# Stick-breaking logs as two fp32r parts, and a reordered last attention stage with more of it on GpSimd

**Profiler page.** How to read it: one execution, slowest core, us unless ns; L and a number is a source line. 1 busy time by engine, 2 the same in 40 slices (tenths; PEclk the granted TensorE clock), 3 DMA queues, 4 the chain that set the end, 5 groups by cost and what they waited for, 6 DMA issues and landing times.

```text
span 1630.0 us, 25806 instructions
## 1 busy us (share of the span) xinstructions
PE 1602.3 (98%) x11133; PEld 1459.2 (90%) x11133; DVE 938.7 (58%) x1174; ACT 768.0 (47%) x994; POOL 147.5 (9%) x174
## 2 busy tenths in 40 slices
PE   8999999999999999999999999999999998899999
PEld 7989999988899998899999889999999997689998
DVE  5866555567665556545565555555655558565554
ACT  5655434365553444443446664433533445554432
POOL 2241000022310000200000010000100003510000
PEclk9999999999999999999999999999999999999999
DMA  8534655643365554555544445555555553256562
GB/s 304 149 104 157 197 190 181 188 150 128 96 202 182 187 193 138 189 186 193 182 155 156 131 138 194 184 182 181 174 188 181 183 179 104 80 180 192 185 190 80
DMA packets 205659, 274.33 MB, mean 168 GB/s; under 512 B 13940, under 2 KB 172746, under 8 KB 205546
## 3 DMA queue, kind: packets, MB, share of 16 engines
q1 hardware_dynamic: 205406, 272.64, 52.1%
q10 hardware_dynamic: 140, 0.04, 0.0%
HBM read 271.53 MB, written 1.13 MB: 167 GB/s over the span
## 4 chain that ended last, share of the span: by engine, by line
PE 91%; ACT 3%; DVE 3%; POOL 1%; issue 1%; DMA 0%; SPq 0%; ACTq 0%; DVEq 0%
PE ps L654 28%; PE ps L656 28%; PE ps L655 28%; PE ps L845 1%; PE ps L855 1%; DVE w_lo L1546 1%; DVE work L2074 1%; PE ps L875 1%; PE ps L1035 1%; ACT junk L1208 1%; ACT hT_hi L1199 1%; ACT work L1458 1%; ACT w_hi L1190 0%; DVE w_lo L1542 0%; ACT w_hi L1187 0%
## 5 line engine op out<-in xcount | busy, mean ns | idle before, releaser
L1546 DVE TENSOR_TENSOR w_lo<-raw,w_hi 128x2048 fp32r<-128x2048 f32 (+1 forms) x203 | 467.0, 2301 | 431.7 <-ACT w_hi L1190 431.3
L654 PE MATMUL ps<-hT_hi,w_hi 128*128 128x256 f32 x2432 | 695.7, 286 | 2.3 <-DVE w_lo L1542 1.0
L656 PE MATMUL ps<-hT_hi,w_lo 128*128 128x256 f32 x2432 | 688.5, 283 | 0.0
L655 PE MATMUL ps<-hT_lo,w_hi 128*128 128x256 f32 x2432 | 688.4, 283 | 0.0
L1190 ACT ACTIVATE w_hi<-raw 128x2048 fp32r<-128x2048 f32 (+1 forms) x203 | 387.5, 1909 | 399.5 <-PE ps L656 398.4
L654 PEld LDWEIGHTS ps<-hT_hi,w_hi 128*128 128x128 f32 x2432 | 466.3, 192 | 9.2 <-issue 2.4
L655 PEld LDWEIGHTS ps<-hT_lo,w_hi 128*128 128x128 f32 x2432 | 466.3, 192 | 3.8 <-issue 0.5
L656 PEld LDWEIGHTS ps<-hT_hi,w_lo 128*128 128x128 f32 x2432 | 466.3, 192 | 0.0
L654 PE MATMUL ps<-w_hi,ffT 128*128 128x512 f32 x576 | 229.1, 398 | 0.0
L655 PE MATMUL ps<-w_lo,ffT 128*128 128x512 f32 x576 | 227.5, 395 | 0.0
L656 PE MATMUL ps<-w_hi,ffT 128*128 128x512 f32 x576 | 227.4, 395 | 0.0
(11 more groups left out here) (195 smaller groups left out, 1267.1 us busy)
## 6 DMA issues: line engine op xcount, KB each, us to landing
raw<-in_ffn_w_gate_up SPq DMA_DIRECT2D x176, 512.0 KB, 4.8
raw<-in_ffn_w_down SPq DMA_DIRECT2D x44, 1024.0 KB, 4.9
raw<-in_w_gate SPq DMA_DIRECT2D x44, 512.0 KB, 4.0
raw<-in_w_up SPq DMA_DIRECT2D x44, 512.0 KB, 5.1
raw<-in_w_down SPq DMA_DIRECT2D x22, 1024.0 KB, 4.9
raw<-in_w_in SPq DMA_DIRECT2D x18, 1024.0 KB, 5.6
raw<-in_sb_w_in SPq DMA_DIRECT2D x12, 1024.0 KB, 5.1
raw<-in_w_o SPq DMA_DIRECT2D x16, 512.0 KB, 4.4
```

Of the source, the lines that this page charges most:

```text
L654: e.matmul(o, a_hi, b_hi, start=start, stop=False)
L655: e.matmul(o, a_hi, b_lo, start=False, stop=False)
L656: return e.matmul(o, a_lo, b_hi, start=False, stop=stop)
L1546: e.tensor_tensor(lo, r, hi.bitcast(F32), ALU.subtract).then_inc(*lo_split.inc(n))
```

**Starting point.**

| item | value |
|---|---|
| profiled execution: time, span | 1631.8 us, 1630.0 us |
| PE, DVE, ACT, POOL busy | 98%, 58%, 47%, 9% |
| sliding attention, 1352 to 1434 us: PE, DVE, ACT, POOL busy | 71.21, 55.47, 43.22, 34.87 us of 82 |
| of these, 1380 to 1390 us: PE busy, granted clock | 7.13 us, 0.66 |
| stick-breaking, 860 to 964 us: PE busy | 103.74 us of 104 |
| longest wait of PE at L1034 for the logs | 0.2 us |
| POOL: power of 128x8 (L2281) | 1659 ns |
| POOL: scaling of 128x256 and of 128x128 (L2290) | 1092 ns, 599 ns |
| DVE: 128x768 of the logs (L1963) | 0.94 us |
| ACT: 128x768 exponential (L1406) | 0.81 us |

**Reference program.**

```python
# stick_breaking_attention, one block of 128 queries
z = jnp.einsum('bhtd,bhsd->bhts', qb, kb).astype(jnp.float32) * scale
log_beta = jax.nn.log_sigmoid(z)
log_keep = jnp.where(causal, log_beta - z, 0.0)
later = lax.cumsum(log_keep, axis=3, reverse=True) - log_keep
weights = jnp.where(causal, jnp.exp(log_beta + later), 0.0)
outs.append(jnp.einsum('bhts,bhsd->bhtd', weights.astype(vb.dtype), vb))
...
# sliding_window_attention
q = rms_norm_2(q, q_gain)
k = rms_norm_2(k, k_gain)
q = apply_partial_rope(q, cos[:, :, None, None, :], sin[:, :, None, None, :])
k = apply_partial_rope(k, cos[:, :, None, :], sin[:, :, None, :])
...
scores = jnp.einsum('bntkgd,bnskd->bnkgts', qb, k_band).astype(jnp.float32) * (HEAD_DIM ** -0.5)
scores = jnp.where(mask[None, :, None, None], scores, -jnp.inf)
m = jnp.maximum(jnp.max(scores, axis=-1, keepdims=True), sink)
p = jnp.exp(scores - m)
probs = p / (jnp.sum(p, axis=-1, keepdims=True) + jnp.exp(sink - m))
o = jnp.einsum('bnkgts,bnskd->bntkgd', probs.astype(v_band.dtype), v_band)
return o.reshape(b, s, SW_Q_HEADS * HEAD_DIM) @ w_out
```

**Patch.** In stick-breaking, pairs 0 to 4 have their logs written as a high and a low fp32r part (ScalarE copy, VectorE subtraction), and the products with triangle and ones run on each part. Pairs 5 to 7 keep float32. The steps are placed anew. In the sliding stage, the exponentials become a step of their own behind a half split, the left halves' turns go to the sums' bank, the scaling is one GpSimd operation for each half with a signal for each, and GpSimd takes over the head factors, the last sum of the rotation and the sinks. The `mix` tile is dropped and what it held moves to other tiles; two copies of the first layers wait for two small stores. The core of the diff:

```diff
-        sw_probsT = mix.rearrange("p t d -> p (t d)")[:, 0:1536].rearrange("p (b k s) -> p b k s", b=2, k=2)
+        sw_probsT = proj[:, 0, 1536:3072].rearrange("p (b k s) -> p b k s", b=2, k=2)
...
+        logs_hi, logs_lo = (logs[:, 768 * k:768 * k + 768].rearrange("p (h s) -> p h s", h=2) for k in range(2))
+        later_r, ones_r = logs[:, 1536:1536 + P], logs[:, 1536 + P:1536 + 2 * P]
+        IN_PARTS = (0, 1, 2, 3, 4)
...
-            places = {"value": (10, 11, 17, 18, 24, 24, 28, 29), "mixed": (10, 12, 18, 19, 25, 25, 28, 29),
-                      "abs": (5, 5, 13, 13, 19, 19, 24, 25), "ln": (6, 6, 14, 14, 20, 20, 25, 25),
-                      "keep": (6, 7, 14, 15, 20, 21, 25, 26), "later": (8, 9, 15, 16, 21, 22, 26, 27),
-                      "weigh": (9, 10, 16, 17, 22, 23, 27, 28), "cap": (9, 10, 16, 17, 22, 23, 27, 28),
+            places = {"value": (11, 12, 18, 20, 24, 24, 28, 29), "mixed": (11, 13, 19, 21, 25, 25, 28, 29),
+                      "abs": (5, 5, 13, 13, 19, 19, 24, 25), "ln": (5, 5, 14, 14, 20, 20, 25, 25),
+                      "keep": (6, 6, 14, 14, 20, 20, 25, 26), "part": (6, 9, 14, 16, 20), "later": (9, 10, 16, 17, 22, 22, 26, 27),
+                      "weigh": (10, 11, 17, 18, 23, 23, 27, 28), "cap": (10, 11, 17, 18, 23, 23, 27, 28),
                       "score": (4, 4, 12, 12, 18, 18, 23, 24)}
-            for kind in ("mixed", "abs", "ln", "keep", "later", "weigh", "cap", "score", "value"):
+            for kind in ("mixed", "abs", "ln", "keep", "part", "later", "weigh", "cap", "score", "value"):
...
-            out = [p[0], p[1], ("heads", 0, 0), ("heads", 0, 1), ("v_out",), ("hi", 2), ("k_norm",), p[2], ("heads", 1, 0),
-                   ("lo", 2), ("k_scale",), ("hi", 3), p[3], ("k_turn",), ("heads", 1, 1), ("lo", 3), ("q_norm", 1),
-                   p[4], ("q_turn", 1), ("heads", 2, 0), ("hi", 4), p[5], ("q_scale", 1), ("score", 0), ("heads", 2, 1),
-                   ("lo", 4), p[6], ("q_turn", 2), ("scale", 0), ("score", 1), ("heads", 3, 0), ("q_norm", 2),
-                   p[7], ("scale", 1), ("q_scale", 2), ("score", 2), ("heads", 3, 1), ("hi", 5, 0), ("q_norm", 3),
-                   ("turn", 0, 1), ("lo", 5, 0),
-                   p[8], ("turn", 0, 0), ("q_turn", 3), ("heads", 4, 0), ("scale", 2), ("score", 3), ("hi", 5, 1),
-                   ("turn", 1, 1), ("lo", 5, 1),
-                   p[9], ("turn", 1, 0), ("heads", 4, 1), ("value", 0), ("hi", 6, 0), ("q_scale", 3), ("scale", 3),
-                   ("lo", 6, 0), ("score", 4), ("q_turn", 4), ("q_norm", 4)]
+            out = [p[0], p[1], ("heads", 0, 0), ("heads", 0, 1), ("v_out",), ("hi", 2), ("k_norm",), ("lo", 2), p[2], ("k_scale",),
+                   ("heads", 1, 0), ("hi", 3), p[3], ("k_turn",), ("heads", 1, 1), ("q_norm", 1), ("lo", 3),
+                   p[4], ("q_turn", 1), ("heads", 2, 0), ("hi", 4), p[5], ("score", 0), ("heads", 2, 1), ("q_norm", 2),
+                   ("exp", 0), ("lo", 4), p[6], ("q_turn", 2), ("heads", 3, 0), ("scale", 0), ("score", 1), ("hi", 5, 0),
+                   p[7], ("exp", 1), ("heads", 3, 1), ("score", 2), ("scale", 1), ("lo", 5, 0), ("q_norm", 3), ("hi", 5, 1),
+                   ("turn", 0, 1), ("exp", 2),
+                   p[8], ("turn", 0, 0), ("q_turn", 3), ("heads", 4, 0), ("score", 3), ("lo", 5, 1), ("scale", 2),
+                   ("turn", 1, 1), ("hi", 6, 0), ("exp", 3),
+                   p[9], ("turn", 1, 0), ("heads", 4, 1), ("q_norm", 4), ("score", 4), ("value", 0), ("scale", 3), ("lo", 6, 0),
+                   ("q_turn", 4)]
             for u in range(2, 8):
                 halves_ = (6 + (u - 1) // 2, (u - 1) % 2)
-                out += [("turn", u, 1), ("out", u - 2, 0), ("turn", u, 0), ("value", u - 1), ("hi", *halves_), ("out", u - 2, 1)]
+                out += [("turn", u, 1), ("value", u - 1), ("out", u - 2, 0), ("hi", *halves_)]
                 if u + 2 < 8:
-                    out.append(("scale", u + 2))
-                if u == 2:
-                    out.append(("q_scale", 4))
-                out.append(("lo", *halves_))
+                    out += [("exp", u + 2), ("scale", u + 2)]
+                out += [("turn", u, 0), ("lo", *halves_), ("out", u - 2, 1)]
                 if u + 3 < 8:
                     out.append(("score", u + 3))
-            return out + [("value", 7), ("hi", 9, 1), ("lo", 9, 1), ("out", 6, 0), ("out", 6, 1)]
+            return out + [("out", 6, 0), ("value", 7), ("hi", 9, 1), ("lo", 9, 1), ("out", 6, 1)]
...
-                w.wait_ge(sb_keep, (p, "masked"))
+                w.wait_ge(sb_keep, (p, "lo" if p in IN_PARTS else "masked"))
                 for k in range(2):
                     b = b0 + k
+                    if p in IN_PARTS:
+                        for part in (logs_hi, logs_lo):
+                            e.matmul(ps[:, b, P:S], ones_r, part[:, k, S:384], start=False, stop=False, skip_group_check=True)
+                        for part in (logs_hi, logs_lo):
+                            last = e.matmul(ps[:, b, 0:384], later_r, part[:, k, :], start=False, stop=part is logs_lo,
+                                            skip_group_check=True)
+                        continue
...
             def slide_turn(u, t):
 
                 pr = sw_probs[:, u % 4]
-                w.wait_ge(scaled, u)
-                for b in ((4, 5), (TURNED,))[t]:
-                    wait_bank(b)
+                w.wait_ge(scaled, (u, t))
+                wait_bank((SUM, TURNED)[t])
                 for k in range(2):
                     if t == 0:
-                        last = e.transpose(ps[:, 4 + k, 384:512], pr[:, k, 0:P], ident)
+                        last = e.transpose(ps[:, SUM, S + P * k:S + P * k + P], pr[:, k, 0:P], ident)
                     else:
                         for c in range(NT):
                             last = e.transpose(ps[:, TURNED, k * S + c * P:k * S + c * P + P], pr[:, k, P + 1 + c * P:2 * P + 1 + c * P],
                                                ident)
                 last.then_inc(*probs_turned.inc(("sw", u, t)))
                 if t == 0:
-                    bank_free[4] = bank_free[5] = (probs_v, ("sw", u))
+                    bank_free[SUM] = (probs_v, ("sw", u))
                 else:
                     bank_free[TURNED] = (probs_a, ("sw", u))
...
+            def stick_part(p):
+                w.wait_ge(sb_keep, (p, "masked"))
+                if p:
+                    w.wait_ge(sb_later, p - 1)
+                e.activation(logs_hi, stick_memory(p)[1], ACT.Copy).then_inc(*sb_parts.inc(p))
...
+                w.wait_ge(sunk, u)
...
-                    elif kind == "score":
+                    elif kind == "exp":
                         slide_exps(step[1])
...
             def stick_keep(p):
                 b0 = 4 + 2 * (p % 2)
                 a, lk = stick_memory(p)
+                if p == 0:
+                    w.wait_ge(d_const, "const")
+                    e.tensor_copy(later_r, later)
+                    e.tensor_copy(ones_r, ones)
                 w.wait_ge(sb_abs, (p, "ln"))
                 if p >= 2:
-                    w.wait_ge(sb_later, p - 2)
+                    w.wait_ge(*((sb_keep, (p - 2, "lo")) if p - 2 in IN_PARTS else (sb_later, p - 2)))
                 e.scalar_tensor_tensor(out=lk, in0=ps[:, b0:b0 + 2, 0:384], scalar=0.0, in1=a, op0=ALU.max, op1=ALU.add
                                        ).then_inc(*sb_keep.inc((p, "kept")))
                 w.wait_ge(sb_keep, (p, "kept"))
                 e.tensor_tensor(diagonal(lk), diagonal(lk), causal, ALU.mult).then_inc(*sb_keep.inc((p, "masked")))
+
+            def stick_part(p):
+                w.wait_ge(sb_parts, p)
+                e.tensor_tensor(logs_lo, stick_memory(p)[1], logs_hi.bitcast(F32), ALU.subtract).then_inc(*sb_keep.inc((p, "lo")))
...
-                w.wait_ge(normed_v, (g, t, "products"))
-                e.tensor_tensor(m[:, :, 0:16], a.rearrange("p (h f) -> p h f", h=n), b.rearrange("p (h f) -> p h f", h=n), ALU.add
-                                ).then_inc(*normed_v.inc((g, t)))
-
-            def slide_factors(part, h0, n):
-
-
-                ss, mean = (a[:, :, h0:h0 + n] for a in (head_ss, head_mean))
+
+            def slide_factors(part, n):
+
                 for t in range(NT):
                     a = P * t if part == 0 else S * (2 * part - 1 + t)
+                    h0 = 16 if part == 0 else 4 * part - 4
                     w.wait_ge(*((heads_squared, t) if part == 0 else (proj_a, ("sw", part, t))))
...
-                e.tensor_copy(view(pr[:, 0, P:P + 1], [[386, 2], [S + 1, 2]]), view(neg_sinks[:, 2 * u:2 * u + 2], [[1, 2], [0, 2]]))
...
-                e.tensor_copy(sw_probsT[:, u % 2, :, 0:P], ps[:, 4:6, 384:512]).then_inc(*probs_v.inc(("sw", u)))
+                e.tensor_copy(sw_probsT[:, u % 2, :, 0:P], ps[:, SUM, S:2 * S].rearrange("p (k s) -> p k s", k=2)
```

(110 more changed lines are left out.)

22 lines of the change are left out of this document (5 added, 17 removed).

**Predicted.** The prediction took TensorE, busy 98% of the span, to set the time. From 1632.6 us it took off 8 us for the last attention stage and 3 us for stick-breaking, giving 1621.6 us, range 1615 to 1629.

**Effect.** New time over old: 0.993, so faster.

The changed kernel took 1620.64 us (median of 4 runs, 1619.58 to 1621.85); the kernel before, on the same chip, 1632.43 us (1630.52 to 1633.16). The ratio is 0.993, interval 0.9913 to 0.9947: 11.8 us faster. The profiled execution took 1619.63 us, its span is 1617.8 us.

What follows compares the result with a forecast made beforehand.

Steps and rivals of the forecast that it cites:

- The shared banks make TensorE wait; moving the left turns to another bank gains nearly 8.2 us.: Last attention stage: left turns share banks 4 and 5 with scores; moving them removes nearly all 8.2 us of waits.
- Weight splits ahead of the exponentials help.: Last attention stage: this order helps ScalarE and VectorE hold the gain from the bank move; no size of its own.
- About 2 us at half clock come back.: Last attention stage, 1383.3 to 1388.4 us: half clock after the longest waits costs about 2 us, which should return.
- GpSimd's chain brings about 2 us of new waits.: Last attention stage, around key turn and first query groups: GpSimd's added small steps cost about 2 us of new waits.
- The forecast's other side: GpSimd's chain paces 1365 to 1400 us: 8 us more waits, 10 us more at half clock, 1637 us; slower chance 0.05.
- The two-part logs save 3 us.: Stick-breaking: float32 products become two fp32r parts; ten half pairs save 3 us.
- The price of the products: Stick-breaking: a half pair's products fall from 0.87 us to about 0.5 us, perhaps 0.57 with short products.
- off the path: Stick-breaking: copy and subtraction cost ScalarE and VectorE about 0.8 us a pair each, without delay; TensorE waits only 0.2 us.
- 8 and 3 us: Forecast gains: 8 us in the last attention stage, 3 us in stick-breaking.

**Why the prediction was right in its time and wrong in its main reason.**

**The main cause.** In the last attention stage the new order of steps cut chains that ran through ScalarE, VectorE and TensorE; the stage went from 83.3 to 75.0 us, 8.4 of the measured 11.8 us. With the old order put back under everything else that changed, the stage took 88.6 us. The order needs one condition: VectorE must not stand at GpSimd's power ahead of the heads' products. With the small steps back on VectorE and such a wait, the stage took 82.1 us; with the same steps there and most of the wait gone, 78.3 us. Most of the gain came at the start of the stage (40.7 to 34.9 us), where before VectorE waited 1.71 us for the power, the half split stood behind late exponentials, TensorE waited 2.87 us, and its clock fell to half. Less came in the steady run of units (42.6 to 40.1 us). There a closed loop of exponentials, copies, half split, low part and maxima took 6.52 us a unit; now two copies and the half split stand beside the loop, and it takes 5.91 us. The rest of the gain is 2.4 us of the stick-breaking stage.

**"The shared banks make TensorE wait; moving the left turns to another bank gains nearly 8.2 us."** This step failed. The two longest waits were indeed there (5.1 us at the turns, 3.1 us at the scores) and fell to 1.2 and 0.3 us. But with the turns put back in the score banks the changed kernel lost only 0.6 us of its stage, and with the bank moved alone the kernel before lost 1.3 us and kept its 6.52 us a unit: TensorE waited 8.5 us ahead of the values instead. I read a bank from the list of waits; the reason was that VectorE's maxima and copies came late, behind exponentials, half splits and GpSimd's power. I summed waits instead of following one back.

**"Weight splits ahead of the exponentials help."** Said in passing, it was the half of the order that matters most, and it holds only with the other half. Exponentials put back at their scores in the changed kernel: 90.5 us. Exponentials moved behind the half splits in the kernel before and nothing else: 90.4 us, as the values stood right behind the left turn, which waited for the maxima. The change also moves the left turn behind the values of the unit before and an output product, so that the way through turn, values, sums' copy and half split spans two units (11.83 us). Which single swap beside the exponentials would be enough was not tried, nor were the signals by half and the scaling's new form by themselves.

**"About 2 us at half clock come back."** Right in kind, too low by a third: about the same number of products kept TensorE busy 72.61 us before and 69.61 us after; the granted clock of the stage rose from 0.96 to 1.00. TensorE had stood idle for 1.15, 0.79 and 2.87 us within six microseconds just before the stretch at half clock (0.55 from 1384 to 1389 us); in the changed kernel its longest wait of the stage was 1.4 us and the clock stayed up. So of the 8.4 us, 5.2 us are less idle time (10.8 to 5.6 us) and 3.0 us less busy time. The slower kernels lost by the clock as well: with the exponentials put back at their scores it was 0.95 in the start and 0.90 behind it, and TensorE was busy 74.7 us for 69.4, which is 5.3 of the 15.5 us lost.

**"GpSimd's chain brings about 2 us of new waits."** The waits are there: TensorE waits 1.4 us for the rotation's last sum, VectorE 1.8 us for the factors (2.5 us before) and ScalarE 3.1 us for the sinks. But the sign of the whole was wrong: with the small steps on VectorE again the stage took 78.3 us, 3.3 us more; with the rotation's sum and the sinks alone there, 1.3 us more. Not all of that is VectorE's work, since the clock took 1.6 us of the 3.3. With VectorE's wait for the power put back at the start, 3.8 us more were lost (82.1 us). What counted was what stands in VectorE's line, not that GpSimd is slower at it. The forecast's other side, GpSimd pacing the stage, came as a path and not as a loss: the group of four steps took 4.5 us at most, as reckoned, and the chain that ended last runs over GpSimd for 17 of the 22.6 us from 1357.4 us on. But TensorE was not held by it for more than 0.7 us at once, and with the small steps on VectorE the start was as long (34.7 and 34.9 us).

**"The two-part logs save 3 us."** The term was mis-sized: the stage gained 2.4 us, of which the parts 2.0 us (with float32 logs and all else changed it took 118.2 us, against 116.2) and the new places of the steps 0.4 us. The price of the products was right in the later pairs, 0.59 us less a pair where 0.6 was reckoned, and lower in the first two (0.42 and 0.49 us): all five together kept TensorE busy 2.5 us less. Short products are not as cheap as their columns: two of 128 columns took 0.17 us (876.68 to 876.85), where 256 columns in one took 0.12 us. What was left out is a new wait of 0.53 us for the subtraction on VectorE, which I had called off the path.

**The sum.** I had 8 and 3 us; the stages gave 8.4 and 2.4 us, 10.7 us together, and about a microsecond of the 11.8 us is what runs of one kernel differ by. In the two profiled executions that was a lower clock (0.95) of the kernel before between 664 and 700 us. That the time came within a microsecond is in part luck: the waits that I summed were real and were freed, though not by what I said, the clock gave a microsecond more than I had, and the run-to-run difference filled what the logs lacked.

**What to carry to other kernels.**

A list of waits tells where TensorE stands, and a wait for a buffer whose releaser is itself late only moves when the buffer is doubled. Follow the longest wait back over all engines, and one steady unit to the same instruction of the next: where the pieces touch without a gap, the chain or the period is what to shorten. Then look whether a piece in it takes longer than elsewhere, and what another engine does beside it. Test parts of a reordering in both directions, on the kernel before and on the changed one; here every part tried on the old order made the stage slower (by 1.3 us, by 7.1 us and, bank, GpSimd's steps and signals together, by 5.3 us), and the whole made it 8.4 us faster.

**What the runs showed of the hardware.**

GpSimd's scaling and VectorE's low part slow each other, and it matters which starts first. In the changed kernel:

```profile
1400.74 2.60 POOL L2316 TENSOR_TENSOR work<-work,small 128x512 f32<-128x512 f32 x2 [3.18 <-DVE small L2094]
1400.90 1.96 DVE L1562 TENSOR_TENSOR w_lo<-raw,w_hi 128x1024 fp32r<-128x1024 f32 x1
...
1373.83 1.20 DVE L1562 TENSOR_TENSOR w_lo<-raw,w_hi 128x1024 fp32r<-128x1024 f32 x1
1373.99 2.50 POOL L2316 TENSOR_TENSOR work<-work,small 128x512 f32<-128x512 f32 x2 [1.77 <-DVE small L2094]
```

Apart from each other the low part takes 1.22 us (at 1410.16) and the scaling 1.61 us (at 1379.91). With the scaling 0.16 us ahead, as in the steady run, they take 1.96 and 2.60 us; with the low part 0.16 us ahead, it keeps its 1.20 us and the scaling takes 2.50 us. Before, the scaling was a tensor_scalar operation; it too started ahead (1399.86, low part at 1400.20), and the low part took 1.22 us and the scaling 3.52 instead of 2.99 us. The Trainium skill, page GPSIMD Engine Reference, section Key points, says that GpSimd shares its SBUF interfaces with VectorE, with contention when a VectorE instruction has two SBUF inputs. The trace agrees for the low part, which has two; that VectorE itself loses 0.7 us when GpSimd's operation came first and has two inputs as well, and nearly nothing when it has one and a scalar, is what these traces add. The 0.7 us lie in the loop of the steady run. A scaling with one input, or one that starts behind the low part, was not tried in the new order.

GpSimd's small steps have no fixed price, and the ends of the operations show what holds them. The multiplication of 128x8 at L2286 took 0.20 us twice (1376.46 and 1382.71) and 2.18 us twice:

```profile
1357.25 2.28 DVE L1566 TENSOR_TENSOR w_lo<-raw,w_hi 128x2048 fp32r<-128x2048 f32 x1
1357.41 2.18 POOL L2286 TENSOR_TENSOR small<-small 128x8 f32<-128x8 f32 x1 [1.99 <-DVE small L2061]
```

Both long ones (the other at 1365.24, low part at 1365.08) started 0.16 us behind a low part of VectorE and ended 0.06 us after it. The last factor step (L2292) took 0.20 us apart from low parts, and 0.78 and 0.81 us where it started within one, again to 0.06 us after its end. So 2.0 of the 4.5 us of a group of factors are time behind VectorE's own low part. Spans on this engine are rough, but the ends agree in all these cases. With the old order of steps put back, where no low part ran beside it, the same multiplication took 0.20 us all four times; no run moved it alone.
